# P times V of each attention step three steps behind its scores

### Which function is being tuned?

```python
h = rms_norm(x, pre_mix_norm[i]); z = h @ w_in[i]
z_a, z_b, z_c, z_d = jnp.split(z, [3 * GW, 5 * GW, 7 * GW], axis=-1)
out_a = rms_norm(merge_heads(moba_attention(qa, ka, va)), out_norm_a[i])   # block-sparse, causal
...                                                                        # out_b gating, out_c convolution
a = softmax(causal(q1 @ k1.T)) - lam * softmax(causal(q2 @ k2.T))          # group D, per head
od = rms_norm(a @ v, diff_subln_g[i], eps=1e-5) * (1.0 - lam_init)
y = jnp.concatenate([out_a, out_b, out_c, out_d], axis=-1) @ w_out[i]
x = x + rms_norm(y, post_mix_norm[i])
```

### Which lines change?

V of step i moves from slot i + 2 to slot i + 3, and with it E, F1 and F2 of each unit and the tokens that are placed by them (the unit's norm, and the masked queries of later tiles). The exception is the last unit of a layer: its F1 stands in the same slot as E, and F2 and its norm stay in the slots that they had. Buffers, banks and instructions stay as they are.

```diff
--- before.py
+++ after.py
@@ -457,11 +457,13 @@
 
             slots = [[] for _ in range(len(ATT) + 12)]
             for i, st in enumerate(ATT):
-                slots[i + 2].append(("V",) + st)
+                slots[i + 3].append(("V",) + st)
             for u in UNITS:
-                i = ATT_AT[last_step(u)] + 2
+                i = ATT_AT[last_step(u)] + 3
                 slots[i].append(("E",) + u)
-                slots[i + 1].append(("F1",) + u)
+                slots[i if u == UNITS[-1] else i + 1].append(("F1",) + u)
+                if u == UNITS[-1]:
+                    i -= 1
                 slots[i + 2].append(("F2",) + u)
                 g, c, qt, hh = u
                 if g == "d" and hh == 1:
```

### What does the profiler show before the change?

The page is one execution under the profiler, slowest core; times in us unless marked ns, Lnnn a source line. Parts: engine busy times, 40 slices in busy tenths (PEclk is TensorE's granted clock), DMA queues, the critical chain, the costliest instruction groups (busy, mean ns, idle before and its releaser), DMA issues.

```text
span 2717.5 us, 40213 instructions; the slowest of 8 cores (2702.2 to 2717.5 us)
## 1 busy us (share of the span) xinstructions
PE 2233.6 (82%) x11344; PEld 1022.9 (38%) x11344; DVE 1429.8 (53%) x2146; ACT 1394.7 (51%) x2191; POOL 931.4 (34%) x939
## 2 busy tenths in 40 slices
PE   1587779877868999999968687887768699999998
PEld 0343434432323434444425243343323244344443
DVE  3535452543368483848364546245335756555646
ACT  3324557666655362736242266676655546354633
POOL 2312331223463260626313125022227425253523
PEclk8787889988989999999989798898889899999999
DMA  7223434630113544443362233335121254444435
GB/s 184 71 35 40 70 63 55 108 68 31 71 58 117 168 136 159 139 141 117 126 175 44 33 68 73 56 56 96 40 85 47 77 171 142 158 142 136 141 103 174
DMA packets 59887, 270.09 MB, mean 99 GB/s; under 512 B 7360, under 2 KB 9152, under 8 KB 54624
## 3 DMA queue, kind: packets, MB, share of 16 engines
q1 hardware_dynamic: 46672, 210.30, 23.4%
q0 software_dynamic: 13008, 57.22, 13.9%
HBM read 305.83 MB, written 57.67 MB: 134 GB/s over the span
## 4 chain that ended last, share of the span: by engine, by line
PE 50%; DVE 16%; issue 12%; POOL 9%; ACT 7%; DMA 4%; DVEq 0%; POOLq 0%; ACTq 0%; SPq 0%
PE psp L1001 10%; PE psp L991 9%; PE psp L748 6%; PE psp L829 5%; PE psp L810 5%; PE psp L879 4%; POOL yt L1725 4%; DVE hT_sb L1555 3%; DVE tap L1569 3%; PE psp L1012 3%; PE psp L980 2%; POOL fT L1738 2%; PE psp L771 2%; DMA wdns<-wdn_s 1%; DVE ocp L1413 1%
## 5 line engine op out<-in xcount | busy, mean ns | idle before, releaser
L991 PE MATMUL psp<-hT_sb,wups 128*128 128x512 bf16 x2816 | 648.7, 386 | 53.1 <-DVE tap L1571 50.1
L1081 ACT ACTIVATE P<-psp 128x1024 bf16<-128x1024 f32 x480 | 414.9, 892 | 261.6 <-PE psp L810 129.9
L991 PEld LDWEIGHTS psp<-hT_sb,wups 128*128 128x128 bf16 x2816 | 272.4, 99 | 414.7 <-issue 116.5
L1001 PE MATMUL psp<-fT,wdns 128*128 128x512 bf16 x1408 | 318.4, 382 | 16.4 <-DMA wdns<-wdn_s 12.0
L1569 DVE SCALAR_TENSOR_TENSOR tap<-psp,pv_sb,tap 128x511 f32<-128x511 f32 x352 | 262.0, 744 | 85.1 <-ACT tap L1274 79.9
L1274 ACT ACTIVATE tap<-psp,pv_sb 128x512 f32<-128x512 f32 x352 | 268.6, 775 | 39.0 <-PE psp L991 36.6
L1571 DVE SCALAR_TENSOR_TENSOR tap<-psp,pv_sb,tap 128x510 f32<-128x510 f32 x352 | 263.4, 748 | 37.7 <-DVE tap L1569 1.4
L1738 POOL TENSOR_TENSOR fT<-tap 128x512 bf16<-128x512 f32 x176 | 226.5, 1289 | 123.9 <-ACT tap L1279 109.5
L1200 ACT ACTIVATE sq<-psp 128x512 bf16<-128x512 f32 x128 | 76.3, 596 | 319.3 <-PE psp L1001 279.5
L1561 DVE TENSOR_SCALAR yt<-psp,pv_sb 128x512 f32<-128x512 f32 x96 | 71.8, 748 | 309.0 <-ACT sq L1200 309.0
L829 PE MATMUL psp<-P,vD 128*128 128x512 bf16 (+3 forms) x640 | 183.5, 371 | 55.5 <-DVE ocp L1413 55.3
(11 more groups left out here) (166 smaller groups left out, 2960.8 us busy)
## 6 DMA issues: line engine op xcount, KB each, us to landing
wups<-wup_s SPq DMA_DIRECT2D x176, 512.0 KB, 3.5
wdns<-wdn_s SPq DMA_DIRECT2D x64, 704.0 KB, 4.2
wup_s<-w_up POOLq DMA_DIRECT2D x44, 512.0 KB, 8.4
wgs<-wgt_s SPq DMA_DIRECT2D x32, 512.0 KB, 3.9
wdn_s<-w_down POOLq DMA_DIRECT2D x16, 704.0 KB, 9.6
ws<-w_in POOLq DMA_DIRECT2D x40, 256.0 KB, 5.7
xst<-xT SPq DMA_DIRECT2D x4, 2048.0 KB, 13.4
x<-xT SPq DMA_DIRECT2D x4, 2048.0 KB, 8.9
```

Of the source, the lines that this page charges most:

```text
L991: i = e.matmul(pair[:, gi, :], lhsT=wups[n % 3][:, kc, gi, :], rhs=hT[:, kc, sl(t)], start=kc == 0, stop=kc == 7)
L1001: i = e.matmul(bank, lhsT=wdns[n % 2][:, j, :], rhs=fT[:, j, :], start=j == 0, stop=j == NJ - 1)
L1081: e.activation(out=p_slot(st)[:, :, c0:512], in_=PS.of("s", l, *st)[:, :, c0:512], func=AF.Exp, scale=0.125 if st[0] == "a" else DSCALE).t ...
```

### What were the times without the change?

| | us |
|---|---|
| median of 3 runs | 2790.44 |
| lowest and highest of them | 2720.69, 2939.45 |
| the profiled execution's own time | 2719.08 |
| its span, slowest core | 2717.5 |
| its spans, all cores | 2702.2 to 2717.5 |
| TensorE matmul busy | 2233.6 (82%) |
| VectorE, ScalarE, GpSimd busy | 1429.8, 1394.7, 931.4 |

### Faster or slower?

The kernel now needs 1.3% more time.

The changed kernel is slower: against the kernel before, the ratio is 1.0129, with a 95% interval from 1.0101 to 1.0158. The median of its 4 runs is 2751.51 us (2748.22 to 2767.8); the profiled execution took 2752.36 us and its spans are 2726.1 to 2750.8 us, against 2702.2 to 2717.5 us before. Medians of the kernel before are raised by disturbed runs (2790.44 us for three, 2755.57 us with a fourth), and the ratios leave those out.

What follows compares the result with a forecast made beforehand. In attention TensorE, working in order, was taken as close to the limit, about 1.5 us per full step. The sum was 0 removed, 0 added and 10 us of shuffling on 2719, giving 2723 us, between 2700 and 2795.

Steps and rivals of the forecast that it cites:

- such long waits are dealt anew: At unit ends in attention: which fill meets a unit's end shifts one slot, reshuffling long waits, plus or minus 10 us.
- The distance buys nothing: P times V in attention: one more step from its exponential gains nothing directly, since V hardly waits, 1.6 us in one wait.
- The waits for exponentials stay: On the score matmuls in attention: 32.3 us in 45 waits, set by the score banks, which the change leaves alone.
- Copy and next V move together: First V of a unit waiting for the copy of O, 63.7 us in 29 waits: room stays one S and its fill.
- The way to the slower side: On VectorE: shifted copies fall behind the convolution's normalisation more often, doubling 63.7 us and slowing later matmuls: about 2790 us.

### Why was the prediction wrong?

The forecast was 2723 us, no change, with "such long waits are dealt anew, with no preferred sign: an estimated plus or minus 10 us" as the only term of the sum that was not zero. The kernel became 1.29% slower, which is 35 us on 2719 us. This term is the step that failed: it measured plus 32.4 us in the two attention stretches of core 7, out of 33.6 us for the whole core. That 2751.51 us lies between the stated 2700 and 2795 is luck, since the upper end was wide for the scatter of the times before.

**Main cause.** The end of each unit (its last P times V matmul, the copy of its sums, the scaling and the norm) stands one slot later, while the fill (projections, rotations and statistics of the other groups, spread over the slots) keeps its slots. On engines that work in order this puts work that TensorE waits for behind fill that is itself late. With the fill moved a slot later too, and every P times V matmul ("V") still three steps behind its scores, the ratio to the kernel before is 1.0010 (0.9998 to 1.0021): the whole loss of 1.29% is gone. With the distance of three inside the units alone it is 0.9990 (0.9979 to 1.0001). With the unit's end alone moved, the cores of the dies at a granted clock of 0.92 or more had a middle span of 2743.3 us, against 2707.7 us for the kernel before and 2737.8 us for the changed one. The Trainium skill says of the queues of ScalarE, VectorE and GpSimd that they are "strict FIFO" (PSUM — Partial Sum Buffer, Engine vs sequencer instructions). This case's traces agree: squares whose input was ready at 326.73 us started at 330.53 us, behind a rotation that stood ahead of them.

**Two kinds of places account for most of it.** (1) At the first differential unit of each layer, VectorE's copy of the sums O came behind a rotary product that waited 12.51 us for the DMA of a rotary table, and TensorE's first V of the unit idled 10.48 us in the first layer and 6.22 us in the second (core 7); in part this replaces a wait of 4.92 and 4.31 us for the copy a unit later. Moving that one projection behind the copy gave back 0.45 points of the 1.29. (2) GpSimd's squares for a unit's norm came behind a rotation of 2.66 us, and the statistic on TensorE, which stands two slots further, idled 3.46 us. Moving all such squares one slot earlier, ahead of the rotation, gave back 0.68 points. Each of the two carries a noise of about 0.35 points, and the two repairs were not run together; if they add, they cover 1.13 of 1.29 points.

**The distance buys nothing: right.** The argument was that a score matmul already waits, for its pair of banks, for the exponential of two steps before, and that V stands behind it. With the distance of three inside the units alone the ratio was 0.9990, so the run bears it out.

**The waits for exponentials stay: wrong.** They rose on one core from 32.6 to 42.5 us. With the distance alone they rose as well, to 40.4 us on the scores plus 8.6 us on V (2.8 us before), and the time did not: waits for the copy fell from 60.0 to 52.5 us in exchange. With the unit's end alone moved, at the old distance inside the units, they rose too (on another core from 32.5 to 44.9 us), so the distance is not their only cause.

**Copy and next V move together, so the room between them stays one score matmul pair and its fill: wrong.** The distance in slots stays, but the room depends on what lies in VectorE's queue ahead of the copy, and that changed from slot to slot. In total the waits for the copy rose only from 60.0 to 66.7 us on core 7, so for this wait alone the guess of 10 us held, though the longest wait went from 4.9 to 10.5 us; the rest of the loss lies in waits that the sum did not name.

**The missing term.** The sum had no term for the norm tokens that move with the unit. They gave at least as much, by the repairs (0.68 against 0.45 points, within the noise): waits for the squares rose from 18.8 to 31.1 us, and waits for the convolution's statistics from 7.0 to 16.7 us, since there a token of the unit's end and the convolution's tokens meet in another order. (That last cause was read from the order of the tokens and not tried by itself; the wait is 7.0 us in both runs that keep the old order of fill and unit end, and 15.4 to 16.8 us in all others.) The way to the slower side that the prediction named, copies behind the convolution's normalisation doubling their wait, named the right kind of cause, an in-order queue, at the wrong place and with twice the size.

**No preferred sign: the moves of single units do go both ways, but they don't cancel.** By the starts of the score matmuls in the two traces, units of the first layer changed by up to +8.4, +4.6 and +3.8 us, and others by up to -4.0, -3.8 and -3.6 us (core 3); they left 15.1 us in the first layer and 16.5 us in the second. Most come back in the second layer with the same sign, since both layers have the same order, so they double and don't average out. The estimate had no account of that. That the first layer's sum came out positive was not forecast and follows from no rule shown here: it is the sum of which fill happens to meet which unit's end in this kernel.

### What carries over to other kernels?

When a token moves in a software pipeline, list for each engine what it now stands behind, above all items that wait for a DMA or for a third engine; the distance between producer and consumer in slots says little about it. Moving everything that belongs together by the same amount is a cheap test of whether a distance or an order costs the time. Where the same order is repeated in each layer, a shuffle of waits doesn't average out.

### What did the runs show of the hardware that had not been expected?

The DMA that loads the rotary table moves the same 1 MB in every kernel, and yet the product that waits for it started between 7.85 and 15.20 us after its issue, on core 7 in different kernels. The short time is from the run in which GpSimd's weight loads are issued behind it; the times of the kernel before reach 15.4 us on another core, so the long ones are no effect of the change. In the changed kernel this is the order of issue:

```profile
281.93 0.50 POOL L1676 DMA_DIRECT2D wup_s<-w_up  x1
283.81 0.34 SPq L1817 DMA_DIRECT2D rope<-rope_s  x1
```

The packets that start between 283.9 and 289.7 us are, by queue (packets, MB, their time as a share of the 16 engines over the window; it counts packets by their start, and so can exceed 100%):

```profile
q0 software_dynamic: 161, 0.79, 111.7%
q1 hardware_dynamic: 1, 0.01, 0.3%
```

The table's packets are the 144 of queue q1. Up to 5.9 us after the issue one of them had started, while those of queue q0, which GpSimd's loads use, filled the engines. With the weight loads issued behind it, all 144 started within 7.4 us of the issue.

The rows below show what a long stall costs TensorE beside its own length (core 7 of the changed kernel: the stretch and its length, then busy time and instructions of TensorE, its weight loads, VectorE, ScalarE and GpSimd, the granted clock, the DMA share and GB/s).

```profile
290.50:301.20 10.70, 0.33 (x6) 0.15 (x3) 2.19 (x4) 1.44 (x4) 0.00 (x0) 0.75 0.65 140
301.30:303.50 2.20, 2.20 (x8) 0.93 (x9) 1.00 (x4) 1.57 (x3) 0.00 (x0) 0.50 0.00 0
```

TensorE does 0.33 us of work in 10.70 us, and in the 2.20 us behind that its granted clock is 0.50, the lower level of 1.2 GHz, where the first pair of V matmuls takes 1.01 us. At this place the cost is not new with the change: in the kernel before, a like pair took 1.01 us behind the wait of 4.92 us, at a granted clock of 0.50 (299.80 to 303.50 us). Behind a wait of 3.23 us for such a copy, with a granted clock of 1.00 in the 5.90 us before, it took 0.59 us.
